# Key and value pages in another order on the load queue, and four tie steps moved between attention groups

## The chip, the cores and the metric

One core of a Trainium2 chip runs the whole program. The metric is device time in microseconds for one execution. Five engines work side by side, each in its own order: TensorE (PE, matmuls and transposes), VectorE (DVE), ScalarE (ACT), GpSimd (POOL) and SyncE (SP), which here issues nearly all the DMA transfers. Engines wait for each other only through semaphores.

## The reference

The reference is one inference layer with two token mixers and a feed-forward network, for a prompt of 1024 tokens and, beside it, for 8 sequences that each decode one token with 1024 cached keys. What matters for the change is the second mixer:

```python
score = einsum(iw, relu(einsum(iq, ik_all)))      # causal
_, idx = lax.top_k(score, topk)                   # 256 keys of each query
o = softmax(q . k_all[idx]) @ v_all[idx]          # 8 heads, 2 key heads
# decode: k_all, v_all = cache_k, cache_v [page_table], 8 pages of 128 rows each
mix = concat(rms_norm(out_a), rms_norm(out_b)) @ w_out
x = x + g1 * mix ;  x = x + g2 * (silu(h2 @ w_gate) * (h2 @ w_up)) @ w_down
```

The first mixer is a short convolution and a gated linear recurrence over time (`h_t = a_t h_(t-1) + b_t`), of 512 channels.

## The kernel before

Everything is laid out with 128 partitions; queries come in 8 tiles of 128 rows, and the recurrence's 512 channels are 4 tiles. The stages follow one another on TensorE: input projections (to about 330 us of the span), attention of the prompt (to about 470), decode attention (to about 500), the output projection in 24 groups (to about 610), the FFN (to the end).

**Attention of the prompt.** The loop variable `n` runs over 16 groups: tile `n // 2`, key head `n % 2`. Each engine has its own loop over `n`, with all of its work written out by hand. In step `n`, VectorE takes the reciprocal of the sums of group `n + 1` (`inverse`), masks four logit blocks of group `n + 2` (`masked`), places the result of group `n - 1` (`place`), and after that does whatever tables put on this step: `SCAN_AT` (the recurrence's four scans, at n = 8 to 13; the end of each raises `s_lh`), and `TIE_AT`. The masks of the selected keys must be finished before their tile is masked: for each of the tiles 5, 6, 7 and the decode rows a tie step of four parts resolves equal scores (`tie_step`: 0 compares, 1 is a prefix sum, 2 and 3 are combinations, the last one raises `s_kept`). `TIE_AT[t][step]` is the `n` at whose end VectorE does the part. GpSimd, in its loop, multiplies out the inverse diagonal (`inverse_diagonal`, L1146), turns finished masks into biases at the `n` of `CONVERT_AT` (`converted`, L1153) and, in every second step, splits the next query tile into a high and a low half (`q_stacked`, L1159 and L1161), which TensorE then transposes (L3223). Logits are L3236 and L3237, transposed probabilities L3247, values L3261.

**Pages.** The cached keys and values of the decode sequences come in 8 sets for each of the two, K0 to K7 and V0 to V7. `pages()` (L791) loads one set: it reads 8 page numbers into registers and issues 8 transfers of 64 KB (L796). The buffers lie on storage that is in use before: K1, K2, K0, and V4, V5, V0, V1 on tiles of the recurrence, which come free with `s_lh` 1 to 4; V6 and V7 on the tie steps' scratch (`s_kept` 8); V2 and V3 on the transposed probabilities (`s_hd`). All of it is issued by SyncE, in program order. Behind it stand `load_out(0)` to `(2)`, the first three units of w_out, which wait until TensorE has transposed the first key pages (`s_dkt`), as they use their storage (L757).

**Decode attention.** For each set b TensorE transposes its 8 pages (`turned_pages`, L3374), ScalarE copies the result (`page_keys_out(b)`, L1593) and TensorE multiplies (L3380). ScalarE's program between them is written out too:

```python
            page_keys_out(4)
            for n in range(LT):
                mix_high(1, n)
            high(U_OUT)
            act.wait_ge(s_gbc, 2)
            ...
            page_keys_out(5)
            high(U_OUT + 1)
            page_keys_out(6)
```

`high(U_OUT)` (L1651, its copy is L1382) waits for `load_out(0)` and makes the high half of the first w_out unit; GpSimd makes the low half (L1040). The output projection (L3427 to L3429) needs both; the values are multiplied (L3464) after its third group.

Of the kernel before, what the change touches and what calls it, by code (L numbers as in the profile page):

```python
# [100 lines left out]
KEYS_N, KEYS_STEP = 8, 4  # L101
F_TOPK = 0x43800000
KEY_CONSTS = (31, 16, 1, 65535, -1, -2147483648, 0x7FFFFFFF, 1 << 23, F_TOPK)
CONVERT_AT = (0, 2, 4, 6, 8, 11, 14)
EARLY_TIES = 3
EARLY_W = P * (FIRST_SEL + EARLY_TIES)
TIE_AT = ((0, 4, 5, 5), (6, 6, 7, 7), (8, 9, 10, 10), (12, 12, 13, 13))
LAST_CHUNKS = ((0, 256), (256, 256), (512, 256), (768, 264))
LAST_ORDER = (0, 3, 1, 2)
Y_ORDER = (0, 1, 7, 8, 6, 2, 3, 4, 5)  # L110
# [124 lines left out]
def build(nc, a, o):  # L235
    ctx = ExitStack()
    with ctx:
# [3 lines left out]
        def sem(name):  # L241
            return ctx.enter_context(nc.semaphore(name))
# [45 lines left out]
        def at(name, shape, off, dt=F32):  # L288
            return nc.alloc_sbuf_tensor_at(name, shape, dt, offset=off)
# [28 lines left out]
        C_OFF = (RP + 39328, Q5, Q5 + 16384, Q5)  # L318
        C_LEN = (KD * IQK * 4, 8192, 8192, 8192)
        craw = [at(f"craw{j}", [P, KD, w], C_OFF[j]) for j, (_, w) in enumerate(CHUNKS)]  # L320
        cL = [at(f"cL{j}", [P, KD, w], C_OFF[j], F32R) for j, (_, w) in enumerate(CHUNKS)]
        cH = [at(f"cH{j}", [P, KD, w], C_OFF[j] + C_LEN[j], F32R) for j, (_, w) in enumerate(CHUNKS)]

        score = at("score", [P, S_ALL], RP + 39328)
# [59 lines left out]
        kpg = [at(f"kpg{i}", [P, PG, P], RING + 4096 * slot) for i, slot in enumerate((2, 0, 1, 7, 3, 4, 5, 6))]  # L384
        vpg = [at(f"vpg{i}", [P, PG, P], off) for i, off in
               enumerate([Q5 + 8192, Q5 + 12288, IPG, IPG + 4096, Q5, Q5 + 4096, IPG + 8192, IPG + 12288])]
# [163 lines left out]
        s_ivp = [sem(f"index_then_v_pages_loaded{i}") for i in range(NPAIR)]  # L550
        s_pg = sem("k_pages_loaded")
# [128 lines left out]
        def _(sp):  # L680
# [110 lines left out]
            def pages(dst, name, ready, b):  # L791
                _, page = nc.values_load_multi_w_load_instructions(pt_sb[0:1, b * PG:(b + 1) * PG],
                                                                   engines=[mybir.EngineType.SP],
                                                                   min_val=0, max_val=NPOOL - 1)
                for g in range(PG):
                    sp.dma_start(dst[b][:, g, :],  # L796
                                 a[name][0][bass.ds(page[g], 1)].rearrange("a s k d -> (a s) (k d)")
                                 ).then_inc(ready, 16)
# [8 lines left out]
            sp.wait_ge(s_gx, 9)  # L807
            for b in (6, 3):
                pages(kpg, "cache_k", s_pg, b)
            for c, (key, value) in enumerate(((1, 4), (2, 5), (0, 0))):  # L810
                sp.wait_ge(s_lh, c + 1)
                pages(kpg, "cache_k", s_pg, key)
                pages(vpg, "cache_v", s_ivp[value // 2], value)
            sp.wait_ge(s_lh, LT)
            for b in (4, 5):
                pages(kpg, "cache_k", s_pg, b)
            pages(vpg, "cache_v", s_ivp[0], 1)
            sp.wait_ge(s_kept, NSEL)
            pages(vpg, "cache_v", s_ivp[3], 6)

            def load_out(g):
                n = g % KD
                load_unit(U_OUT + g, out_src[:, :, n * P:(n + 1) * P])

            for g in range(SLOTS):
                sp.wait_ge(s_dkt, g + 1)
                load_out(g)
            pages(vpg, "cache_v", s_ivp[3], 7)
            sp.wait_ge(s_hd, NG)
            sp.dma_start(xT[:, 0:3, :], spill[:, 0:3, :]).then_inc(s_spill, 16)  # L830
            for b in range(2, 4):
# [68 lines left out]
            for v in range(NST):  # L900
                if v + 2 < NST:
                    load_pair(v + 2)
                b = v // 4
# [85 lines left out]
        def _(pool):  # L989
# [148 lines left out]
            def inverse_diagonal(n):  # L1138

                s = GRP * (n % (AHEAD + 1))  # L1140
                pool.wait_ge(s_pn, n + 1)
                if n == 1:
                    pool.wait_ge(s_modk, ADA)
                if n >= 2:
                    pool.wait_ge(s_hd, n - 1)
                pool.tensor_tensor(pdg[n % 2][:], ident.unsqueeze(1).to_broadcast([P, GRP, P]),  # L1146
                                   pinv[:, s:s + GRP].unsqueeze(2).to_broadcast([P, GRP, P]), ALU.mult).then_inc(s_pdg, 1)

            def converted(n):
                i, m, w, off = SEL[n]  # L1150
                pool.wait_ge(s_kept, n + 1)
                sc = score[0:m, off:off + w]
                pool.tensor_scalar(sc, sc, -NEG, NEG, ALU.mult, ALU.add).then_inc(s_sel, 1)  # L1153
# [10 lines left out]
            for n in range(NG):  # L1164
                if n + 1 < NG:
                    inverse_diagonal(n + 1)
                if n in CONVERT_AT:
                    converted(CONVERT_AT.index(n))
                if n % NKV == 0 and n // NKV + 2 < NTT:
# [739 lines left out]
        def _(dve):  # L1909
# [374 lines left out]
            def tie_step(n, step):  # L2284
                i, m, w, off = SEL[n]
                thr = keyX[0:m, n:n + 1].bitcast(F32)
                sc = score[0:m, off:off + w]
                e, p = (eqb, preb) if n < EARLY_TIES else (late_eq, late_pre)
                e, p = e[0:m, 0:w], p[0:m, 0:w]
                if step == 0:  # L2290
                    V.tensor_scalar(e, sc, thr, None, ALU.is_equal)
                    dve.drain()
                elif step == 1:
                    V.tensor_tensor_scan(p, e, e, 0.0, ALU.add, ALU.max)
                    dve.drain()
                elif step == 2:
                    stt(e, p, cnt[0:m, n:n + 1], e, ALU.is_le, ALU.mult)
                    dve.drain()
                else:
                    stt(sc, sc, thr, e, ALU.is_gt, ALU.add)  # L2300
                    dve.drain().then_inc(s_kept, 1)
# [17 lines left out]
            def scan(c, part):  # L2319

                a, h = ga[c], conv_out(c)
                if part == 0:
                    dve.wait_ge(s_gx, 1 + LT + c + 1)
                    V.tensor_tensor(a[:, T:NTOK], a[:, T:NTOK], stT[:, c:32:4], ALU.mult)
                    V.tensor_tensor_scan(h[:, 0:T], a[:, 0:T], h[:, 0:T], 0.0, ALU.mult, ALU.add)
                    dve.drain()
                    return
                V.tensor_tensor(h[:, T:NTOK], h[:, T:NTOK], a[:, T:NTOK], ALU.add)
                V.tensor_copy(lasts[:, c:c + 1], h[:, T - 1:T])
                dve.drain()  # L2330
                V.tensor_copy(lasts[:, 4 + c:36:4], h[:, T:NTOK])
                V.tensor_tensor(gel[:, c, :], gel[:, c, :], h, ALU.mult)
                dve.drain().then_inc(s_lh, 1)
                if c == LT - 1:
                    V.tensor_copy(vnew[:], vt[0:NB, NTT, :])
# [114 lines left out]
            for n in range(NG):  # L2450
# [12 lines left out]
                for c, part in SCAN_AT.get(n, ()):  # L2463
                    scan(c, part)
                for t in range(len(TIE_AT)):
                    for step in range(4):
                        if TIE_AT[t][step] == n:
                            tie_step(EARLY_TIES + t, step)
# [1226 lines left out]
```

## Time and profile before

| | |
|---|---|
| Time, median of 3 | 1294.27 us (1292.5 to 1294.41) |
| The profiled execution | 1294.27 us, span 1292.3 us |
| Busy: TensorE | 1257.2 us, 97% of the span |
| Busy: VectorE, GpSimd, ScalarE | 850.3, 741.2, 669.6 us |
| TensorE on the chain that ended last | 80% |
| Mean DMA rate | 154 GB/s |

The span is the time from the first to the last instruction in the profile; the execution's own time is 2 us longer. An engine's busy time leaves out its waits. The chain that ended last is found from the last instruction backwards, at each step to whatever released it. In the timelines, an entry in square brackets is the idle time of the engine before the instruction and who ended it; "x8" says that eight equal ones are merged.

### The profile page before, as it was taken

Reading aid. Unit: us, or ns where it says so; the run is one execution under the profiler, and the core shown is the slowest. Engines: PE = TensorE matmul, PEld = TensorE weight load, DVE = VectorE, ACT = ScalarE, POOL = GpSimd, SP = SyncE. Lnnn points to the kernel's source line nnn. Section 1 sums busy time; section 2 is a strip of 40 time slices with the busy share of each in tenths; the row PEclk is TensorE's granted clock in tenths of the full one; section 3 lists DMA queues with packets and bytes.
Section 4 is the critical chain, followed back from the end, with each engine's and each line's share of the span. In section 5 each row is a group of like instructions: output and inputs, shape, how many; then the busy total and the mean of one; then the engine's idle time right before and its main releaser. Section 6 shows DMA issues by size and latency. Waiting matters only on the chain.

```text
span 1292.3 us, 25303 instructions
## 1 busy us (share of the span) xinstructions
PE 1257.2 (97%) x9537; PEld 1155.0 (89%) x9537; DVE 850.3 (66%) x1595; ACT 669.6 (52%) x1151; POOL 741.2 (57%) x477
## 2 busy tenths in 40 slices
PE   6999999989899999999999999999999999999998
PEld 4777999878676667999999999999999999999998
DVE  6777889887688958568963554455545553644595
ACT  5657888968877766455443333333333336211115
POOL 2242448990332103555787787887878857765620
PEclk9899999999899999999999999999999999999999
DMA  9722106532101236655212253432534269999633
GB/s 353 284 72 69 51 25 212 172 131 82 50 1 34 63 103 203 211 163 162 97 67 66 101 194 132 165 131 102 195 131 165 99 232 320 333 336 348 238 128 132
DMA packets 128298, 198.86 MB, mean 154 GB/s; under 512 B 16839, under 2 KB 100111, under 8 KB 117680
## 3 DMA queue, kind: packets, MB, share of 16 engines
q1 hardware_dynamic: 128032, 193.01, 43.6%
q10 hardware_dynamic: 144, 4.23, 0.8%
q8 instruction: 76, 1.25, 0.4%
q14 instruction: 46, 0.38, 0.1%
HBM read 144.07 MB, written 53.18 MB: 153 GB/s over the span
## 4 chain that ended last, share of the span: by engine, by line
PE 80%; DVE 6%; POOLq 3%; POOL 2%; DVEq 2%; ACT 2%; SPq 1%; issue 1%; DMA 1%; ACTq 0%
PE ps L3563 31%; PE ps L3583 15%; PE ps L3427 2%; PE ps L3247 2%; PE ps L3429 2%; PE ps L3428 2%; PE ps L3261 2%; PE ps L3115 2%; PE ps L3117 2%; PE ps L3116 2%; PE ps L3236 1%; DMA ada_part<-in_ada_w 1%; PE ps L3237 1%; PE ps L3153 1%; PE ps L3146 1%
## 5 line engine op out<-in xcount | busy, mean ns | idle before, releaser
L3583 PE MATMUL ps<-input,down_H 128*128 128x258 f32 x1120 | 180.1, 283 | 1.6 <-DVE acc L2836 1.5
L3583 PEld LDWEIGHTS ps<-input,down_H 128*128 128x128 f32 x1120 | 153.9, 190 | 2.2 <-issue 1.1
L3563 PE MATMUL ps<-comb,opH 128*128 128x258 f32 x960 | 154.4, 283 | 0.0
L1197 POOL TENSOR_TENSOR opL<-wsum,opH 128x512 fp32r<-128x512 f32 x80 | 124.9, 1570 | 32.7 <-ACT opH L1736 29.4
L1736 ACT CAST opH<-wsum 128x512 fp32r<-128x512 f32 x80 | 49.6, 621 | 168.8 <-POOLq L1185 89.1
L3563 PEld LDWEIGHTS ps<-comb,opH 128*128 128x128 f32 x960 | 131.8, 189 | 0.0
L3563 PE MATMUL ps<-h2H,opH 128*128 128x258 f32 x640 | 129.0, 283 | 0.5 <-DVE h2L L2693 0.5
L3563 PE MATMUL ps<-h2H,opL 128*128 128x258 f32 x640 | 129.1, 283 | 0.0
L3563 PE MATMUL ps<-h2L,opH 128*128 128x258 f32 x640 | 128.6, 282 | 0.0
L1040 POOL TENSOR_TENSOR wL<-wraw,wH 128x1024 fp32r<-128x1024 f32 x28 | 69.5, 2484 | 86.3 <-ACT wH L1382 85.8
L2836 DVE TENSOR_TENSOR acc<-ps,acc 128x516 f32<-128x516 f32 x112 | 76.5, 694 | 61.6 <-PE ps L3583 61.1
L1389 ACT ACTIVATE junk<-score,keyX 128x896 bf16<-128x896 f32 (+2 forms) x96 | 106.0, 1106 | 20.7 <-DVE keyX L2207 15.6
L1197 POOL TENSOR_TENSOR opL<-raw,opH 128x512 fp32r<-128x512 f32 x60 | 94.6, 1577 | 33.8 <-ACT opH L1736 33.8
L3583 PE MATMUL ps<-input,down_L 128*128 128x258 f32 x560 | 112.8, 283 | 0.0
L2136 DVE TENSOR_SCALAR_CACHE_REDUCE junk<-score,keyX 128x384 bf16<-128x384 f32 (+5 forms) x138 | 106.3, 826 | 0.3
L3563 PEld LDWEIGHTS ps<-h2H,opH 128*128 128x128 f32 x640 | 99.2, 189 | 0.7 <-issue 0.7
L3563 PEld LDWEIGHTS ps<-h2L,opH 128*128 128x128 f32 x640 | 99.1, 190 | 0.0
L3563 PEld LDWEIGHTS ps<-h2H,opL 128*128 128x128 f32 x640 | 99.0, 189 | 0.0
L3563 PE MATMUL ps<-comb,opL 128*128 128x258 f32 x480 | 96.9, 283 | 0.0
L3583 PEld LDWEIGHTS ps<-input,down_L 128*128 128x128 f32 x560 | 86.7, 190 | 0.0
L1146 POOL TENSOR_TENSOR inverse_diagonal<-consts,keyL 128x512 f32<-128x512 f32 x16 | 16.6, 1040 | 121.9 <-DVE attT L2371 79.0
L2765 DVE TENSOR_TENSOR staged<-gf,staged 128x1032 fp32r<-128x1032 f32 x35 | 58.9, 1682 | 36.6 <-ACT staged L1768 36.6
(526 smaller groups left out, 3523.6 us busy)
## 6 DMA issues: line engine op xcount, KB each, us to landing
down_inputs<-staged SPq DMA_DIRECT2D x35, 1032.0 KB, 4.6
input<-down_inputs SPq DMA_DIRECT2D x35, 1032.0 KB, 6.8
adb<-in_ada_w SPq DMA_DIRECT2D x8, 2048.0 KB, 8.4
wraw<-in_w_out SPq DMA_DIRECT2D x24, 512.0 KB, 4.6
raw<-in_w_gate SPq DMA_DIRECT2D x10, 1024.0 KB, 6.5
raw<-in_w_up SPq DMA_DIRECT2D x10, 1024.0 KB, 5.3
down_block<-in_w_down SPq DMA_DIRECT2D x5, 2048.0 KB, 10.7
ada_part<-in_ada_w SPq DMA_DIRECT2D x3, 2048.0 KB, 15.0
```

Of the source, the lines that this page charges most:

```text
L1040: pool.tensor_tensor(lo[:], raw_[:], hi[:].bitcast(F32), ALU.subtract).then_inc(s_wL, 1)
L1197: pool.tensor_tensor(opL[g % OPS][:], operand(v, p), opH[g % OPS][:].bitcast(F32), ALU.subtract).then_inc(s_wL, 1)
L1389: ins = A(junk[0:m, off:off + w], score[0:m, off:off + w], ACT.Sign, scale=-1.0, bias=keyXs[r % 2][0:m, n:n + 1].bitcast(F32), accum_out=c ...
L1736: nc.scalar.copy(opH[g % OPS][:], operand(v, p)).then_inc(s_wH, 1)
L2136: V.tensor_scalar(junk[0:m, to:to + w], score[0:m, off:off + w], thr[0:m, n:n + 1].bitcast(F32), 0.0, op, ALU.add, accum_out=cnt[0:m, n:n ...
L2765: V.tensor_tensor(stg[n % 2][:, :, 1, :], down_input(b, p), stg[n % 2][:, :, 0, :].bitcast(F32), ALU.subtract).then_inc(s_aL, 1)
L2836: V.tensor_tensor(two(acc[p][:, m, :]), ps[:, 2 * m:2 * m + 2, 0:HC], two(acc[p][:, m, :]), ALU.add).then_inc(s_dne, 1)
L3115: mm(dst, act_h, cH[j][:, k, :], start=(k == 0), stop=False)
L3116: mm(dst, act_h, cL[j][:, k, :], start=False, stop=False)
L3117: ins = mm(dst, act_l, cH[j][:, k, :], start=False, stop=(k == KD - 1))
L3563: ins = mm(ps[:, sum_bank(v, p) + h, 0:HC], weight[s][:, k, :], token[:, k, h * HC:(h + 1) * HC], start=begins, stop=ends, skip_group_chec ...
L3583: ins = mm(ps[:, 2 * m + h, 0:HC], weight[:, f, cc], tok[:, f, part, h * HC:(h + 1) * HC], start=(f == 0 and weight is hi and part == 0), ...
```

## The change

Two tables move work between the steps of the attention loop. In `TIE_AT`, the parts of the first entry (the 768-wide tile) go from steps 0, 4, 5, 5 to 0, 2, 3, 4, and the first part of the second entry (896 wide) from 6 to 5. In `CONVERT_AT`, the fourth conversion goes from 6 to 5. On SyncE the V sets no longer stand between the waits for the recurrence's tiles: V4 and V5 are issued after `s_kept`, V0 after K4 and K5, V7 before the loads of w_out and no longer behind them.

```diff
-CONVERT_AT = (0, 2, 4, 6, 8, 11, 14)
+CONVERT_AT = (0, 2, 4, 5, 8, 11, 14)
-TIE_AT = ((0, 4, 5, 5), (6, 6, 7, 7), (8, 9, 10, 10), (12, 12, 13, 13))
+TIE_AT = ((0, 2, 3, 4), (5, 6, 7, 7), (8, 9, 10, 10), (12, 12, 13, 13))
@@ SyncE
             for b in (6, 3):
                 pages(kpg, "cache_k", s_pg, b)
-            for c, (key, value) in enumerate(((1, 4), (2, 5), (0, 0))):
+            for c, b in enumerate((1, 2, 0)):
                 sp.wait_ge(s_lh, c + 1)
-                pages(kpg, "cache_k", s_pg, key)
-                pages(vpg, "cache_v", s_ivp[value // 2], value)
+                pages(kpg, "cache_k", s_pg, b)
             sp.wait_ge(s_lh, LT)
             for b in (4, 5):
                 pages(kpg, "cache_k", s_pg, b)
-            pages(vpg, "cache_v", s_ivp[0], 1)
+            for b in range(2):
+                pages(vpg, "cache_v", s_ivp[b // 2], b)
             sp.wait_ge(s_kept, NSEL)
-            pages(vpg, "cache_v", s_ivp[3], 6)
+            for b in (6, 7, 4, 5):
+                pages(vpg, "cache_v", s_ivp[b // 2], b)
...
             for g in range(SLOTS):
                 sp.wait_ge(s_dkt, g + 1)
                 load_out(g)
-            pages(vpg, "cache_v", s_ivp[3], 7)
             sp.wait_ge(s_hd, NG)
             sp.dma_start(xT[:, 0:3, :], spill[:, 0:3, :]).then_inc(s_spill, 16)
             for b in range(2, 4):
                 pages(vpg, "cache_v", s_ivp[b // 2], b)
```

## Rows read from the trace of the kernel before

**Rows 1.** The chain of waits, in order of time: start us, us, what.

```profile
497.02 3.76 PE ps L3380 x12
...
514.98 1.88 PE ps L3464 x64
...
657.89 395.47 PE ps L3563 x3288
```

**Rows 2.** TensorE's timeline: start us, us, engine, line, operation, out<-in, idle before it.

```profile
353.13 0.66 PE L3223 MATMUL ps<-consts,stk 128*128 128x128 f32 x4
...
364.90 0.66 PE L3223 MATMUL ps<-consts,stk 128*128 128x128 f32 x4 [0.55 <-POOL stk L1161]
...
470.33 1.09 PE L3374 MATMUL ps<-consts,kpg 128*128 128x128 f32 x8
...
492.98 1.09 PE L3374 MATMUL ps<-consts,kpg 128*128 128x128 f32 x8
```

**Rows 3.** GpSimd's timeline, same columns.

```profile
351.05 0.61 POOL L1159 CAST stk<-qk 128x512 fp32r<-128x512 f32 x1
351.81 1.27 POOL L1161 TENSOR_TENSOR stk<-qk,stk 128x512 fp32r<-128x512 f32 x1
...
361.47 1.95 POOL L1159 CAST stk<-qk 128x512 fp32r<-128x512 f32 x1
...
490.79 2.71 POOL L1040 TENSOR_TENSOR wL<-wraw,wH 128x1024 fp32r<-128x1024 f32 x1 [36.18 <-ACT wH L1382]
```

**Rows 4.** The SyncE queue's timeline, neighbouring issues of one kind merged.

```profile
440.29 5.22 SPq L796 DMA_DIRECT2D kpg<-in_cache_k  x8
448.30 3.94 SPq L796 DMA_DIRECT2D vpg<-in_cache_v  x8
455.03 11.02 SPq L796 DMA_DIRECT2D kpg<-in_cache_k  x16
468.83 10.68 SPq L796 DMA_DIRECT2D vpg<-in_cache_v  x16
479.61 2.58 SPq L757 DMA_DIRECT2D wraw<-in_w_out  x3
...
492.57 10.66 SPq L796 DMA_DIRECT2D vpg<-in_cache_v  x16
503.28 2.70 SPq L757 DMA_DIRECT2D wraw<-in_w_out  x3
```

**Rows 5.** ScalarE's timeline.

```profile
489.66 1.04 ACT L1382 CAST wH<-wraw 128x1024 fp32r<-128x1024 f32 x1
...
491.83 1.01 ACT L1593 COPY kbT<-ps 128x1024 f32<-128x1024 f32 x1
...
507.68 1.05 ACT L1382 CAST wH<-wraw 128x1024 fp32r<-128x1024 f32 x1 [2.80 <-DMA wraw<-in_w_out]
```

**Rows 6.** VectorE's timeline.

```profile
351.10 0.18 DVE L2365 RECIPROCAL keyL<-psum_r 128x4 f32<-128x4 f32 x1 [1.02 <-ACT lg L1520]
...
360.70 2.32 DVE L2294 TENSOR_TENSOR_SCAN late_pre<-late_eq 128x768 f32<-128x768 f32 x1
...
368.39 1.02 DVE L1913 SCALAR_TENSOR_TENSOR score<-score,keyX,late_eq 128x768 f32<-128x768 f32 x1
...
447.05 1.23 DVE L2332 TENSOR_TENSOR gel<-gel,xr 128x1032 f32<-128x1032 f32 x1
...
449.88 1.27 DVE L1913 SCALAR_TENSOR_TENSOR score<-score,keyX,late_eq 8x1025 f32<-8x1025 f32 x1
```

**Rows 7.** The three w_out loads issued between 478 and 484 us.

```profile
DMA to landing us min/median/max: 4.5/6.5/7.5
```

**Rows 8.** Busy time by stretch, with granted clock, DMA share and GB/s last.

```profile
32.00:36.00 4.00, 0.91 (x6) 0.23 (x9) 2.53 (x8) 1.66 (x4) 2.62 (x10) 0.65 1.05 409
36.00:40.00 4.00, 4.00 (x21) 1.71 (x14) 3.05 (x6) 2.16 (x5) 2.78 (x9) 0.50 1.05 381
40.00:44.00 4.00, 4.00 (x33) 3.81 (x32) 3.53 (x6) 2.38 (x4) 1.49 (x4) 0.99 1.07 316
```

## The prediction

> **What bounds the kernel now.** I read the page first, for the bound of the whole: TensorE is busy for almost the whole span, and the other engines for about half to two thirds of it. Then the chain of waits over the stretch that the diff touches, about 330 to 530 us. There the reader is to see that the chain is TensorE nearly all the way: the logits of the last pages (497.02 + 3.76), directly behind them, at 500.78, the first output projection, and after 657.89 one run of FFN matmuls with nothing else in it [rows 1]. So from 500 us to the end a microsecond lost on TensorE is not won back. Only between 340 and 370 us does the chain go round through VectorE, GpSimd and back, for instance where TensorE's query transposes at 353.13 start as soon as GpSimd's last piece (351.81 + 1.27 = 353.08) is there [rows 2, 3]. Third, the SyncE queue, since most of the diff is an order of issues on it [rows 4]. Last, ScalarE's rows around 490 us, for who needs what that queue loads [rows 5].
>
> **What a set of pages costs SyncE.** A call of pages() is eight 64 KB transfers. Eight issues take 3.94 us where nothing is waited for, and the next set starts 2.8 us after the last issue: 448.30 + 3.94 = 452.24, the next at 455.03 [rows 4]; in that gap the queue reads the eight page numbers. Three sets without a wait between them (448.30 to 468.83) give 6.84 us per set. Two sets at 468.83 take 10.68, so 6.74. The queue executes in order, so a set that is put in front of a wait costs everything behind it 6.8 us, however small its data are.
>
> **Edit 1, the pages in another order.** The counted work is the same: 64 K and 64 V transfers. What changes is what stands between two waits.
>
> Before, the sets V4, V5 and V0 ride in the gaps of the wait for the scans of the recurrence (the semaphore s_lh), while the queue has nothing else to do. The last scan's product (L2332 at 447.05 + 1.23, and a drain) is ready at 448.3 [rows 6]. After it come, before: what is left of V0, then K4, K5, V1, V6, and the first three loads of w_out at 479.61 [rows 4]. V7 stands behind those loads.
>
> After: V4, V5 and V0 are gone from those gaps. K0's set, at the latest at its old place (440.29, 5.22 us long, so done by 445.5), ends ahead of 448.3. The queue then idles until s_lh is 4. From 448.3 on it must issue K4, K5, V0, V1, V6, V7, V4, V5: eight sets, and only then load_out(0), (1), (2). The two other waits among them cost nothing: the last tie step, 449.88 + 1.27 = 451.2 [rows 6], is done when the queue comes to V6 at about 478, and the pages that load_out waits for are transposed by then. First issue 448.3 + 2.8 = 451.1; V5 starts seven sets later, 451.1 + 7 x 6.84 = 499.0, and ends at 502.9. So load_out(0) is issued at 503.0 instead of 479.61, 23.4 us later.
>
> Who waits for it: ScalarE converts this unit (high(U_OUT), L1651) at 489.66. Before, the load had landed at about 484.1 (issue + 4.5, the shortest landing of that stretch [rows 7]), so it had some 5.5 us to spare. After, the earliest start is 503.0 + 4.5 = 507.5, hence 17.8 us late. ScalarE is in order too, and behind L1651 stands page_keys_out(5) (491.83) with the later ones, for which TensorE waits before it transposes page 6 (492.98) [rows 2, 5]. So this isn't a late weight alone: TensorE stops at about 493.0 and goes on at 510.8. Nothing covers that: VectorE and GpSimd wait for the same chain. After that the old rhythm runs again, and the second and third load don't add to it (the three issues took 2.58 us together, and ScalarE wants each some microseconds after the one before). GpSimd's low half of the first unit (490.79 + 2.71 before) ends near 511.3, ahead of the first output projection at about 518.5. Term: **+17.8 us**, bounds 17.0 (sets of 6.74, landing 4.4 as from 503.28 to 507.68 [rows 4, 5]) and 21 (landing 7.5).
>
> What gets earlier earns nothing. K4 and K5 come 4 us sooner, but page 0 is transposed at 470.33 right behind other TensorE work, when the old last K page (issued by 466.05) had landed [rows 2, 4]. V7 off the path behind load_out shortens the queue's tail (V2 and V3 from 492.57 to 503.24, load_out(3) at 503.28): that tail now starts at 505.6 and has load_out(3) at 519.4, 16 us later, less than TensorE's delay. The values are first multiplied at 514.98 [rows 1], 14 us behind the start of the first output projection, so V2 and V3 are in time as well.
>
> **The clock after the pause.** TensorE would pause for 17 us. Where it paused early in the kernel, the granted clock was 0.65 in 32 to 36 us, 0.50 in 36 to 40 and 0.99 after 40 [rows 8]: it had dropped to the lower level (1.2 GHz) in a stretch in which TensorE did 0.9 us of work in 4, and it stayed there through the 4 us of full work that followed. Behind the new pause comes transposing and logits work that TensorE itself bounds. Five microseconds at half the clock cost about half of that (5, because the level may come back late in a fifth microsecond): **+2.4 us**, bounds 0 (other work hides it) and 3.4 (half of the 6.8 us that the low level lasted in all, 0.7 of the stretch from 32 to 36 and all of the next).
>
> **Edit 2, the tie steps.** TIE_AT moves four steps of the 768-wide tile and one of the 896-wide: the scan from n = 4 (360.70, 2.32 us) to n = 2, one SCALAR_TENSOR_TENSOR (about 1.0) from n = 5 to n = 3, the last (368.39, 1.02) to n = 4, and the first compare of the next tile from n = 6 to n = 5. No instruction is added.
> - At n = 2 VectorE is free from 350.1 until it has to take the reciprocal at 351.10, after 1.02 us of idling [rows 6]. A 2.3 us scan makes that 1.4 us late. On GpSimd, which at that moment prepares the next query (351.05 and 351.81), the same scan costs time too: beside it at n = 4 the copy L1159 took 1.95 us and not 0.61 [rows 3], so +1.3, up to 2.3 if GpSimd loses the whole scan. TensorE takes up the query at once, so both delays, side by side, give **+1.5**.
> - At n = 4 this goes away. TensorE's wait for the query there was 0.55 us (364.90 [rows 2]), the rest of it is behind TensorE's own work: **-0.55**.
> - The steps at n = 3, 4 and 5 fall where VectorE idles or the scan was. CONVERT_AT moves one GpSimd instruction from n = 6 to n = 5, where GpSimd has no query to prepare. **0**.
> - Sum +1.0; bounds -0.55 (idle moments of the chain take the move) and +2.3.
>
> The Trainium skill, page SBUF — State Buffer, section SBUF: two separate sides, says that GpSimd and a VectorE instruction with two inputs in SBUF exclude each other on a shared port pair, the later one blocked until the first is over. The trace agrees: the copy that began at 361.47 ended at 363.42, behind the scan's end at 363.02. By that rule the move to n = 2 would hold GpSimd's three instructions back to 352.4, and the place would cost 2.0 instead of 1.5, the whole sum 0.5 more.
>
> **Sum.** 17.8 + 2.4 + 1.0 = 21.2. The profiled execution took 1294.27 us with a span of 1292.3, and is the median of the runs shown: 1294.27 + 21.2 = **1315.5 us**.
>
> **Rivals.**
> - *The stall as forecast* (86%): 1310 to 1320.
> - *Only the weight is late* (5%): if page_keys_out did not stand behind the blocked conversion, only the first projection would wait, for 503.0 + 4.5 + 1.0 (ScalarE) + 2.7 (GpSimd) = 511.2 instead of 500.8: +10.4, near 1305. The order of ScalarE's rows (489.66, then 491.83) speaks against it.
> - *A slower queue* (4%): K0's set took 5.22 us instead of 3.94 (440.29 [rows 4]). If half of the eight sets did so, load_out(0) would be another 5.1 us late: 1320.6, and 1325.7 for all. The sets of V0, K4, K5, V1 and V6 took 3.94 to 4.1.
> - *Not slower* (5%): the sets issue fast enough. The load must be issued by 489.66 - 4.5 = 485.2; eight sets in 485.2 - 448.3 = 36.9 us means 4.6 us per set. The issues alone take 3.94, so the 2.8 us between sets would have to shrink to 0.7, if page numbers were read ahead while the queue waits. Then only the ties remain: 1293.7 to 1296.6, likeliest 1295.3. Against it: behind the issues without a wait in between, the gap was 2.8 each time [rows 4].
>
> **How the numbers follow.** A change of 0.2% (2.6 us) is about what a measurement of this kernel can tell from none. The likeliest case gives 1315.5. Its low end is 17.0 + 0 - 0.55 = 16.5 (1310.7), its high end 21 + 3.4 + 2.3 = 26.7 (1321.0). The range of 1309 to 1320 leaves out the rivals below and the last of the high end, under 2 in 10. Slower holds 0.94, within 0.2% 0.04, faster 0.02, which takes the n = 4 gain and a luckier timing of the waits.
>
> **What would show it.** Right: eight sets without a gap on SyncE from 451 to 503; a wait of ScalarE's L1382 for the DMA of w_out, of some 17 us; TensorE idle from about 494 to 511, a granted clock near 0.5 for about 5 us behind it; from 520 us on everything shifted alike. At n = 2 a stretched L1159 or L1161 on GpSimd, at n = 4 none. Wrong: load_out(0) issued before 486, or page_keys_out(5) not behind the wait, or a TensorE pause that ends at the full clock.

## The result, and the profile after

The change makes the kernel slower: 1315.68 us in the median of 4 runs (1315.45 to 1318.39) against 1294.05 us for the kernel before (4 runs, 1292.5 to 1294.41). The ratio is 1.0174, with a 95% interval of 1.0156 to 1.0192, so 20 to 25 us. The forecast was 1315.5.

The profiled execution of the changed kernel took 1317.77 us with a span of 1315.7, so it is 2.1 us above the median of its kernel, while that of before lay at its median. The two profiles therefore differ by 23.4 us in span and not by 21.6. Instructions (25303) and busy times are the same as before within 2 us on each engine: nothing was added, the time is waiting.

The SyncE queue first (start us, us, what, neighbouring equal issues merged). It answers to [rows 4]:

```profile
451.59 12.94 SPq L796 DMA_DIRECT2D kpg<-in_cache_k  x16
467.32 39.21 SPq L796 DMA_DIRECT2D vpg<-in_cache_v  x48
506.63 2.67 SPq L757 DMA_DIRECT2D wraw<-in_w_out  x3
...
524.40 2.61 SPq L757 DMA_DIRECT2D wraw<-in_w_out  x3
```

The eight sets run without a wait. Their first issue is at 451.59, and the first load of w_out goes out at 506.63, where it went at 479.61 before.

ScalarE's timeline, to be held against [rows 5]:

```profile
511.11 1.04 ACT L1382 CAST wH<-wraw 128x1024 fp32r<-128x1024 f32 x1 [20.84 <-DMA wraw<-in_w_out]
...
513.28 1.01 ACT L1593 COPY kbT<-ps 128x1024 f32<-128x1024 f32 x1 [0.15 <-issue]
...
528.73 1.05 ACT L1382 CAST wH<-wraw 128x1024 fp32r<-128x1024 f32 x1 [0.78 <-DMA wraw<-in_w_out]
```

The conversion of the first unit waits 20.84 us for the load (landing 4.5 us after its issue), and the key copy L1593 comes behind it, at 513.28 and no longer 491.83. TensorE, against [rows 2]:

```profile
354.29 0.66 PE L3223 MATMUL ps<-consts,stk 128*128 128x128 f32 x4 [1.37 <-POOL stk L1161]
...
365.43 0.66 PE L3223 MATMUL ps<-consts,stk 128*128 128x128 f32 x4
```

```profile
470.85 1.09 PE L3374 MATMUL ps<-consts,kpg 128*128 128x128 f32 x8
...
514.44 1.97 PE L3374 MATMUL ps<-consts,kpg 128*128 128x128 f32 x8 [20.88 <-ACT kbT L1596]
...
523.77 0.45 PE L3427 MATMUL ps<-mixH,wH 128*128 128x384 f32 x1
```

Three things are to be seen. TensorE waits for the query at 354.29 (1.37 us) and not at 365.43, as before at 364.90 and not at 353.13. At page 0 (470.85) it is half a microsecond late. At page 6 it waits 20.88 us, for ScalarE's key copy, and then the same eight transposes take 1.97 us instead of 1.09. The first projection follows at 523.77, 23.06 us later than before (500.71 in TensorE's own timeline, which [rows 1] has as 500.78). Hardly anything comes after that.

The chain of waits of the changed kernel (start us, us, what) now runs through the queue where it had been TensorE's all the way:

```profile
503.60 0.33 SPq L796
506.63 4.46 DMA wraw<-in_w_out
```

From there it goes on through ScalarE's conversion at 511.11 to TensorE's transposes at 514.44.

The granted clock in two-microsecond stretches (the column before the last two), answering to [rows 8]:

```profile
494.00:496.00 2.00, 0.00 (x0) 0.00 (x0) 0.00 (x0) 0.00 (x0) 0.00 (x0) 1.00 0.04 11
496.00:498.00 2.00, 0.00 (x0) 0.00 (x0) 0.00 (x0) 0.00 (x0) 0.00 (x0) 0.84 0.26 76
498.00:500.00 2.00, 0.00 (x0) 0.00 (x0) 0.00 (x0) 0.00 (x0) 0.00 (x0) 0.50 0.46 124
514.00:516.00 2.00, 1.56 (x8) 1.56 (x8) 2.00 (x3) 1.34 (x3) 1.17 (x2) 0.50 0.97 403
516.00:518.00 2.00, 2.00 (x5) 0.55 (x5) 2.00 (x1) 1.56 (x4) 1.76 (x1) 0.54 0.97 351
518.00:520.00 2.00, 2.00 (x13) 1.25 (x11) 1.73 (x4) 0.37 (x1) 0.00 (x0) 1.00 0.61 147
```

It is 1.00 at first without any work, half (1.2 GHz) from 498 us, still half when the work is back at 514.4, and full again from 518: some 3.6 us of work at the lower level.

### The profile page after: what moved, and what is told of

Its sections match the earlier page's. It is cut to its first block, busy times and chain, and to the rows that moved or that the text cites. A ratio compares the mean times of both kernels' runs of the same rounds, so it can differ in the third digit from the quotient of the medians.

```text
span 1315.7 us, 25303 instructions
## 1 busy us (share of the span) xinstructions
PE 1259.1 (96%) x9537; PEld 1156.0 (88%) x9537; DVE 852.2 (65%) x1595; ACT 670.1 (51%) x1151; POOL 740.5 (56%) x477
## 4 chain that ended last, share of the span: by engine, by line
PE 70%; DVE 8%; SPq 5%; ACT 4%; POOLq 3%; issue 3%; DVEq 2%; POOL 2%; DMA 1%; ACTq 1%
PE ps L3563 30%; PE ps L3583 14%; SPq L796 2%; PE ps L3427 2%; ACT junk L1389 2%; PE ps L3429 2%; PE ps L3428 2%; PE ps L3247 2%; PE ps L3261 2%; PE ps L3236 1%; PE ps L3237 1%; SPq L792 1%; DMA ada_part<-in_ada_w 1%; DVE junk L2136 1%; PE ps L3153 1%
## 5 line engine op out<-in xcount | busy, mean ns | idle before, releaser
L1389 ACT ACTIVATE junk<-score,keyX 128x896 bf16<-128x896 f32 (+2 forms) x96 | 106.0, 1106 | 20.6 <-DVE keyX L2207 15.6
```

Source lines behind the costliest of these rows:

```text
L1389: ins = A(junk[0:m, off:off + w], score[0:m, off:off + w], ACT.Sign, scale=-1.0, bias=keyXs[r % 2][0:m, n:n + 1].bitcast(F32), accum_out=c ...
```

## Experiments

All were timed against the kernel before on the same chip. Its median was 1294.1 to 1294.7 us in those comparisons.

Executions of one kernel differ by 2 to 5 us, and a good part of that lies ahead of the stretch in which the orders on the queue differ in cost. In the profiled executions TensorE comes to the first key pages (page 0, the first transposes of L3374) between 468.25 and 473.85 us. The latest of them had a granted clock of 0.57 from 268 to 272 us, where the kernel before had 1.00. So the stretch from page 0 to the end of the span compares two profiles better than their whole times do:

| Kernel | Page 0 at, us | From there to the end, us | Above before |
|---|---|---|---|
| before | 470.33 | 822.0 | |
| the changed kernel | 470.85 | 844.9 | 22.9 |
| the ties alone | 470.68 | 822.4 | 0.4 |
| the queue order alone | 468.25 | 844.8 | 22.8 |
| one set more ahead | 470.36 | 823.2 | 1.2 |
| two sets more ahead | 468.30 | 833.7 | 11.7 |
| conversions behind the key copies | 473.85 | 841.5 | 19.5 |
| the fourth conversion as well | 470.37 | 836.5 | 14.5 |
| loads ahead of V7, V4 and V5 | 470.58 | 841.2 | 19.3 |
| the same, fourth conversion moved | 470.59 | 837.4 | 15.4 |
| one read for two sets | 471.02 | 837.5 | 15.6 |
| the scan at n = 3 | 468.52 | 821.9 | -0.1 |

### The ties alone

```diff
 (kernel before)
-CONVERT_AT = (0, 2, 4, 6, 8, 11, 14)
+CONVERT_AT = (0, 2, 4, 5, 8, 11, 14)
-TIE_AT = ((0, 4, 5, 5), (6, 6, 7, 7), ...
+TIE_AT = ((0, 2, 3, 4), (5, 6, 7, 7), ...
```

> The kernel before with the two tables of the change and its old queue order. Queue theory (the page sets ahead of the w_out loads carry the loss): the ties are worth only what TensorE shows between 340 and 370 us in the changed kernel: its wait for the query at 354.29 is 1.37 us, and the one at 364.90 is gone; from 390 us on that stretch is 0.5 us late. So 1294.1 + 0.5 = 1294.6, between 1294.1 and 1295.1, first w_out load at about 480. Rival (the ties carry a good part, through GpSimd held back by VectorE's scans): +3 us or more, 1297 and above.

Measured: 1295.08 us, ratio 1.0005 (0.9996 to 1.0014), the same within what the runs tell. The trace is finer. TensorE's timeline, first of this kernel, then of the kernel before:

```profile
344.13 0.41 PE L3236 MATMUL ps<-kT,qT 128*128 128x384 f32 x1 [0.38 <-DVE nb L2358]
...
354.10 0.66 PE L3223 MATMUL ps<-consts,stk 128*128 128x128 f32 x4 [1.38 <-POOL stk L1161]
```

```profile
470.68 1.09 PE L3374 MATMUL ps<-consts,kpg 128*128 128x128 f32 x8
```

```profile
344.46 0.41 PE L3236 MATMUL ps<-kT,qT 128*128 128x384 f32 x1 [0.38 <-DVE nb L2358]
```

From the logits at 344.13 to page 0 it takes 126.55 us; before, from 344.46 to 470.33 [rows 2], 125.87. So the tables cost 0.68 us on TensorE, and no more. With the queue order alone (next) that stretch is 125.87 again.

### The queue order alone

```diff
 (changed kernel)
-CONVERT_AT = (0, 2, 4, 5, 8, 11, 14)
+CONVERT_AT = (0, 2, 4, 6, 8, 11, 14)
-TIE_AT = ((0, 2, 3, 4), (5, 6, 7, 7), ...
+TIE_AT = ((0, 4, 5, 5), (6, 6, 7, 7), ...
```

> The changed SyncE order with the old two tables. Queue theory: all but 0.5 us of the loss, +21 us, about 1315.2 (1314 to 1317); the first load of w_out issued between 502 and 506.5, ScalarE's wait for it 17.5 to 21 us, and at n = 4 TensorE's 0.55 us wait for the query back. Rival (ties and queue need each other, the later scans delaying the queue's own waits): under +15 us.

Measured: 1316.68 us, ratio 1.0166 (1.0153 to 1.018). ScalarE's and TensorE's rows in its profiled execution (1315.03 us):

```profile
507.47 1.04 ACT L1382 CAST wH<-wraw 128x1024 fp32r<-128x1024 f32 x1 [19.78 <-DMA wraw<-in_w_out]
```

```profile
510.80 1.97 PE L3374 MATMUL ps<-consts,kpg 128*128 128x128 f32 x8 [19.83 <-ACT kbT L1596]
...
521.15 0.45 PE L3427 MATMUL ps<-mixH,wH 128*128 128x384 f32 x1
```

Nearly the whole loss is the queue's. The load was issued at 502.91 here and at 506.63 in the changed kernel's profile, with the same order on the queue: 2.6 us of that were there at page 0 already, and the eight sets took 53.9 us in one and 55.0 in the other. The shorter pause earned nothing in this execution. From page 6 to the first projection it takes 10.35 us here, where it took 9.33 in the changed kernel and 7.73 before, as the granted clock was still 0.50 from 514 to 516 us, up to 5.2 us behind the pause. From page 0 to the end the two kernels are within 0.1 us of each other.

### One set more ahead of the loads

```diff
 (kernel before)
             pages(vpg, "cache_v", s_ivp[3], 6)
+            pages(vpg, "cache_v", s_ivp[3], 7)
...
                 load_out(g)
-            pages(vpg, "cache_v", s_ivp[3], 7)
```

> The kernel before with one thing changed: V7's set stands ahead of the three loads of w_out and not behind them. Queue theory: a set costs 6.7 us on the queue, so load_out(0) goes from 479.6 to 486.3 and lands at about 490.9, against 489.66 when ScalarE wants it: slack of 5.5 us used up, +1.3 us, 1295.4 (1294.6 to 1296.6). Rival (the loss grows with each set from the first on, with no slack): +6.7, 1300.8. Rival (the loss is only there when the recurrence's gaps go unused, whatever stands ahead of the loads): no change.

Measured: 1295.56 us, ratio 1.0006 (0.9997 to 1.0015). The interval doesn't part 1.3 from nothing, the trace does. SyncE, ScalarE and TensorE:

```profile
468.87 17.43 SPq L796 DMA_DIRECT2D vpg<-in_cache_v  x24
486.40 2.54 SPq L757 DMA_DIRECT2D wraw<-in_w_out  x3
```

```profile
490.69 1.04 ACT L1382 CAST wH<-wraw 128x1024 fp32r<-128x1024 f32 x1 [0.90 <-DMA wraw<-in_w_out]
```

```profile
494.01 1.09 PE L3374 MATMUL ps<-consts,kpg 128*128 128x128 f32 x8 [0.95 <-ACT kbT L1596]
```

One set moves the load from 479.61 to 486.40, 6.8 us, and TensorE pays 0.95: the rest was slack. A growth of 6.7 us (1300.8) is excluded. Eight transposes at the full 1.09 us say that the clock stayed up over this pause.

### Two sets more ahead of the loads

```diff
 (kernel before)
             for c, (key, value) in enumerate(((1, 4), (2, 5), (0, 0))):
                 sp.wait_ge(s_lh, c + 1)
                 pages(kpg, "cache_k", s_pg, key)
-                pages(vpg, "cache_v", s_ivp[value // 2], value)
+                if value != 4:
+                    pages(vpg, "cache_v", s_ivp[value // 2], value)
...
             pages(vpg, "cache_v", s_ivp[3], 6)
+            pages(vpg, "cache_v", s_ivp[3], 7)
+            pages(vpg, "cache_v", s_ivp[2], 4)
```

(V7 behind the loads is taken out, as above.)

> The kernel before with two sets put ahead of the three loads: V7, and V4 taken out of its gap of the recurrence. Queue theory: load_out(0) at about 493, landed at 497.6, ScalarE 8 us late, TensorE pauses 8 us and its clock falls, 1.6 us more as in the changed kernel: +9.6, 1303.7 (1302 to 1306). Rival (no slack): +13.5, 1307.6. Rival (the clock stays up because the pause is short): +8, 1302.

Measured: 1304.07 us (1303.91 to 1306.24), ratio 1.0077 (1.0064 to 1.009), so about +10 (9.5 between the medians). TensorE:

```profile
499.70 1.97 PE L3376 MATMUL ps<-consts,kpg 128*128 128x128 f32 x8 [6.99 <-ACT kbT L1598]
...
510.04 0.44 PE L3429 MATMUL ps<-mixH,wH 128*128 128x384 f32 x1
```

A pause of 6.99 us, and then the 1.97 us that the transposes took in the changed kernel too: the granted clock is 0.50 here as well when the work is back. To the first projection it takes 10.34 us, so the lower level cost 2.6.

The first load goes out at 491.91 us, in an execution that was 2.0 us ahead of before's at page 0. Counted from page 0, the load goes out 6.8 us later than before with one set more, 14.3 with two, and 26.5 in the changed kernel, and TensorE waits 0.95, 6.99 and 20.88 us. With two sets it had lost another 1.7 us shortly ahead of the pause, at a granted clock of 0.50 from 482 to 484 us, which its wait does not contain (the logits ahead of page 4, six matmuls, took 3.69 us and not 1.99). So the first 5.6 to 5.8 us are free, much as the forecast had it with 5.5, and from there on it is a microsecond for each.

### ScalarE converts the first units behind the key copies

```diff
 (changed kernel)
                 mix_high(1, n)
-            high(U_OUT)
             act.wait_ge(s_gbc, 2)
...
             page_keys_out(5)
-            high(U_OUT + 1)
             page_keys_out(6)
...
             for n in range(LT + 2, KD):
                 mix_high(0, n)
-            high(U_OUT + 2)
+            for u in range(3):
+                high(U_OUT + u)
```

> The changed kernel, but ScalarE converts the three first units of w_out behind the last page_keys_out and not between them. The loads are as late as before this edit (issued at 503 to 506.6). Theory (ScalarE's order turns a late weight into a stop of the key chain): TensorE now runs on to the end of the key logits near 501, and waits there for the first unit: landed 511.1 + 1.0 ScalarE + 2.4 GpSimd = 514.5, so about 13.3 late instead of 21.4, with the clock low behind it (+1.6): total +15, about 1309 (1307 to 1311), 6 to 7 us below the changed kernel. Rival (the late load bounds anyway, ScalarE's order does not matter): 1315.7 as before.

Measured: 1316.25 us, ratio 1.0159 (1.0145 to 1.0174). A miss: no gain of 6 to 7 us. This is the profiled execution that is late at page 0 already, by 3.0 us against the changed kernel's; from page 0 to the end it takes 841.5 us against 844.9. So the traces show a gain of 3.4 us where the medians show none, and either is well short of what was expected. TensorE's waits and ScalarE's:

```profile
515.47 0.69 PE L3426 MATMUL ps<-mixH,wH 128*128 128x384 f32 x1 [11.19 <-POOL wL L1040]
```

```profile
544.88 0.69 PE L3470 MATMUL ps<-consts,pvS 128*128 128x128 f32 x2 [4.26 <-DVEq L2597]
```

```profile
530.62 1.05 ACT L1382 CAST wH<-wraw 128x1024 fp32r<-128x1024 f32 x1 [11.30 <-DMA wraw<-in_w_out]
531.57 1.75 ACT L1611 CAST mixH<-attT 128x384 fp32r<-128x384 f32 x4
```

The first half went as expected. TensorE ran on to the end of the key logits and waited only 11.19 us for the first unit. But the next three loads stand behind the same queue. ScalarE waited 11.30 us for the fourth, with mix_high(1, 4 to 7) behind it (L1611 at 531.57), VectorE waited for those, and TensorE for VectorE's copy of the decode values (4.26 us). The granted clock fell behind either stop (0.50 in the stretches from 508 and again from 546 to 548 us). Neither wait is in TensorE's timeline of before. In the changed kernel this second stop lay just behind the first (ScalarE still waits 0.78 us at 528.73), so removing one uncovered the other.

### The fourth conversion moved as well

```diff
 (kernel of the experiment above)
-            high(U_OUT + 3)
             for n in range(LT, KD):
                 mix_high(1, n)
-            high(U_OUT + 4)
+            high(U_OUT + 3)
             for n in range(LT):
                 mix_high(2, n)
             for n in range(LT, KD):
                 mix_high(2, n)
+            high(U_OUT + 4)
```

> The kernel with the conversions behind the keys, and ScalarE's fourth conversion moved as well, behind mix_high(1, 4 to 7) (the fifth behind mix_high(2, ...)). Why the first move gained nothing, as its trace has it: TensorE ran on and waited 11.2 us for the first unit, but later waited another 4.3 us for VectorE's copy of the decode values, which stood behind mix_high(1, ...) on ScalarE, and that behind the wait of 11.3 us for the fourth load. Theory (two stops of the same kind, the second uncovered when the first is softened): the 4.3 us go, about 1312 (1310.5 to 1313.5). Rival (the w_out weights themselves bound, order does not matter): no change, 1316.

Measured: 1310.36 us (1308.93 to 1312.42), ratio 1.0129 (1.0112 to 1.0146). TensorE's only waits in its profile between 486 and 560 us:

```profile
512.50 0.69 PE L3426 MATMUL ps<-mixH,wH 128*128 128x384 f32 x1 [11.70 <-POOL wL L1040]
```

```profile
537.98 0.44 PE L3426 MATMUL ps<-mixH,wH 128*128 128x384 f32 x1 [0.36 <-POOL wL L1040]
```

The 4.26 us are gone, and with them the second stretch at the lower clock. The time has fallen by 5.9 us between the medians and by 5.0 from page 0 to the end; it lies just below the expected range. So ScalarE's order does turn a late weight into a stop of the key chain, as forecast, but at two places.

### The loads ahead of V7, V4 and V5

```diff
 (changed kernel)
-            for b in (6, 7, 4, 5):
-                pages(vpg, "cache_v", s_ivp[b // 2], b)
+            pages(vpg, "cache_v", s_ivp[3], 6)
...
                 load_out(g)
+            for b in (7, 4, 5):
+                pages(vpg, "cache_v", s_ivp[b // 2], b)
             sp.wait_ge(s_hd, NG)
```

> The changed kernel, but the three first loads of w_out go ahead of V7, V4 and V5, right behind V6. Queue theory: the loads are issued near 483 to 485 and ScalarE does not wait for them; but the three sets, then V2 and V3, now stand ahead of the next three loads: V3 is issued to the end at about 522, landed at 524, where TensorE wants it at 515, and load_out(3) at about 522.5 lands at 527, its halves are ready at 530 where TensorE wants them at about 519.5. The pause moves behind the third group: +10.5, with 1.6 for the clock about +12: 1306 (1303 to 1308). Rival (the pause was all of the loss, and after the first three loads there is room): 1294.5 to 1296.

Measured: 1313.92 us, ratio 1.0154 (1.0137 to 1.0171): neither 1306 nor 1295. TensorE's waits, and ScalarE's:

```profile
523.58 3.64 PE L3465 MATMUL ps<-vpg,dpT 128*32 128x128 f32 x64 [8.34 <-DMA vpg<-in_cache_v]
...
530.13 0.45 PE L3428 MATMUL ps<-mixH,wH 128*128 128x384 f32 x1 [0.45 <-POOL wL L1041]
...
540.82 0.69 PE L3472 MATMUL ps<-consts,pvS 128*128 128x128 f32 x2 [6.21 <-DVEq L2599]
```

```profile
526.55 1.04 ACT L1383 CAST wH<-wraw 128x1024 fp32r<-128x1024 f32 x1 [21.41 <-DMA wraw<-in_w_out]
```

The wait for V3's pages and the fourth unit at 530.13 came as written down. What was left out is the 21.41 us wait of ScalarE with mix_high(1, ...) behind it, and TensorE's 6.21 us for it: the same second stop.

### The same, with the fourth conversion moved

The edit is this one together with the move of `high(U_OUT + 3)` and `high(U_OUT + 4)` shown above.

> The kernel with the three loads ahead of V7, V4, V5, and the same move of the fourth and fifth conversions. Its trace had TensorE waiting 8.3 us for V3's pages, 0.5 us for the fourth unit, and 6.2 us for VectorE's copy, behind mix_high(1, ...) that stood behind a 21.4 us wait of ScalarE for the fourth load. Theory: the 6.2 us go and the 8.3 stay, 1307.7 (1306 to 1309). Rival: no change, 1313.9.

Measured: 1309.35 us (1307.07 to 1309.96), ratio 1.011 (1.0093 to 1.0127). That is slightly above the expected range. In its profile TensorE waits 10.00 us for V3, where 8.3 were expected, and 1.50 for the fourth unit, and not for VectorE's copy:

```profile
525.48 3.64 PE L3465 MATMUL ps<-vpg,dpT 128*32 128x128 f32 x64 [10.00 <-DMA vpg<-in_cache_v]
...
538.62 0.44 PE L3428 MATMUL ps<-mixH,wH 128*128 128x384 f32 x1 [1.50 <-POOL wL L1041]
```

So the place of the loads within the queue decides where TensorE stands still. That it stands still in both places fits what the two orders have in common: V4 and V5 are issued behind the last scan, and no longer in the gaps before it.

### One read of page numbers for two sets

```diff
 (changed kernel)
+            def both(b):
+                _, page = nc.values_load_multi_w_load_instructions(...)
+                for dst, name, ready in ((kpg, "cache_k", s_pg), (vpg, "cache_v", s_ivp[b // 2])):
+                    for g in range(PG):
+                        sp.dma_start(dst[b][:, g, :], a[name][0][bass.ds(page[g], 1)]...).then_inc(ready, 16)
...
             for b in (4, 5):
-                pages(kpg, "cache_k", s_pg, b)
+                both(b)
...
-            for b in (6, 7, 4, 5):
+            for b in (6, 7):
                 pages(vpg, "cache_v", s_ivp[b // 2], b)
```

> The changed kernel, with the page numbers of sequences 4 and 5 read once for K and V: K4, V4 and K5, V5 are issued from one read each. Same transfers, same eight sets ahead of the loads of w_out, two reads fewer. Queue theory (2.8 of a set's 6.8 us are the reads, and SyncE does them one after the other): load_out(0) 5.6 us earlier, total 1310.1 (1309 to 1311.5). Rival (the transfers or their landing set the pace of the queue): no change, 1315.7.

Measured: 1310.45 us (1308.46 to 1311.61), ratio 1.0122 (1.0105 to 1.0139). SyncE and TensorE:

```profile
451.76 4.29 SPq L806 DMA_DIRECT2D kpg<-in_cache_k  x8
456.15 3.69 SPq L806 DMA_DIRECT2D vpg<-in_cache_v  x8
...
473.50 25.62 SPq L796 DMA_DIRECT2D vpg<-in_cache_v  x32
499.22 2.40 SPq L757 DMA_DIRECT2D wraw<-in_w_out  x3
```

```profile
506.76 1.97 PE L3384 MATMUL ps<-consts,kpg 128*128 128x128 f32 x8 [13.03 <-ACT kbT L1606]
```

V4 (456.15) follows K4 without the 2.8 us gap. The load goes out 47.5 us after the first issue, not 55.0. The two reads are 5.6 us of that, and most of the rest is that the slow single issues among the 64 were less slow in this execution. TensorE waits 13.03 us, and 5.2 us of the loss between the medians, or 7.3 from page 0 to the end, are back with the same transfers. What fills the queue is SyncE's own instructions, the reads of the page numbers among them, not the data.

### The scan at n = 3

```diff
 (kernel before)
-TIE_AT = ((0, 4, 5, 5), ...
+TIE_AT = ((0, 3, 4, 5), ...
```

> The kernel before with the 768-wide tile's parts at n = 0, 3, 4, 5: the prefix scan at the end of n = 3, where GpSimd has no query to prepare. Theory (the scan costs at n = 2 mainly through GpSimd, held back while VectorE reads two inputs): no stretched copy or conversion on GpSimd at that place, TensorE's waits for the query at n = 3 and n = 5 both near zero; VectorE's reciprocal 1 us late, partly hidden: 1293.9, within 0.5 us of before and of the changed tables. Rival (it is VectorE's lateness alone, not GpSimd's): the same 1.2 us appear at n = 3 as did at n = 2, 1295.2 or more.

Measured: 1293.81 us, ratio 0.9992 (0.9983 to 1.0001), not told from the kernel before. TensorE, GpSimd and VectorE:

```profile
343.27 0.41 PE L3236 MATMUL ps<-kT,qT 128*128 128x384 f32 x1 [0.38 <-DVE nb L2358]
...
351.94 0.66 PE L3223 MATMUL ps<-consts,stk 128*128 128x128 f32 x4
...
363.09 0.66 PE L3223 MATMUL ps<-consts,stk 128*128 128x128 f32 x4
```

```profile
468.52 1.09 PE L3374 MATMUL ps<-consts,kpg 128*128 128x128 f32 x8
```

```profile
349.17 0.62 POOL L1153 TENSOR_SCALAR score<-score 128x512 f32<-128x512 f32 x1
```

```profile
353.95 1.77 DVE L2294 TENSOR_TENSOR_SCAN late_pre<-late_eq 128x768 f32<-128x768 f32 x1
```

From 343.27 to page 0 takes 125.25 us, 0.62 less than before. From the query at n = 3 to the one at n = 5 it is 11.15 us (before 364.90 - 353.13 = 11.77), without any wait at either. The scan takes 1.77 us, with no GpSimd work beside it. VectorE's reciprocal is late here too (355.79 us, 0.7 later than before when counted from the logits), and TensorE does not feel it. What the scan cost at n = 2 was GpSimd's time: there L1153, beside the scan, took 1.94 us, as GpSimd and VectorE in the changed kernel show:

```profile
350.21 1.94 POOL L1153 TENSOR_SCALAR score<-score 128x512 f32<-128x512 f32 x1
352.21 0.61 POOL L1159 CAST stk<-qk 128x512 fp32r<-128x512 f32 x1
```

```profile
349.84 1.90 DVE L2294 TENSOR_TENSOR_SCAN late_pre<-late_eq 128x768 f32<-128x768 f32 x1
```

## Why the prediction was right, and where its steps were off

**The queue, right; its pace slightly off.** Sets without a gap from 451 on, the loads behind them, ScalarE stopped with the key copies behind it, TensorE stopped at page 6: all as forecast. The stop was forecast as 17.8 us, with bounds of 17.0 and 21; in the profile it is 20.9. The difference is the time of the eight sets: 55.0 us from the first issue to the load's, where 6.84 us per set gave 51.9. In other executions profiled it was 53.9 (queue order alone), 53.2 (conversions behind the key copies) and 53.5 (the fourth as well). Most single issues take 0.33 us, but three of these 64 took 0.77, 1.82 and 1.60. These three are 3.2 us above the usual, which is the whole difference; in the other executions three issues, at about the same places, are 1.4 to 2.1 us above. The row of K0's set (5.22 us for eight issues, [rows 4]) had shown one such, and the sum spread it over none of the others; the rival of a slower queue held it, at 4%, and 3.1 of the 5.1 us of its smaller price came in. The landing, 4.5 us, was exact.

**The clock, 1.6 to 2.6.** Forecast 2.4, measured 523.77 - 514.44 = 9.33 us against 500.71 - 492.98 = 7.73 us for the same work: 1.6. The lower level lasted 3.6 us of work here and not five. But the same stretch took 10.35 us with the queue order alone, 10.34 with two sets more and 9.77 (506.76 to 516.53) with one read for two sets: 2.6, 2.6 and 2.0. So the term was not mis-sized; it varies by a microsecond from one execution to the next.

**The ties, smaller.** Forecast +1.0, measured +0.68 on TensorE. At n = 2 it was +1.3 (from the logits at 344.3 to the query at 354.29) against 1.5, and at n = 4 -0.63 against -0.55. The Trainium skill's rule of the shared port pair (SBUF — State Buffer, SBUF: two separate sides) fits what happened at n = 2: L1153 began 0.4 us behind the scan and ended at 352.15, 0.4 us behind the scan's end of 351.74. It was the conversion that was held, the copy and the subtraction behind it kept their 0.61 and 1.26 us. The scan was shorter than assumed (1.90, not 2.32, which is what it took at n = 4 with GpSimd's work begun beside it), so the place cost 1.3 us, less than the 2.0 that the rule gave with the longer scan.

**The sum.** 20.9 + 1.6 + 0.7 = 23.2 of the 23.4 us between the two spans. The median of the runs lies 21.6 above before. The mechanism was right; that 1315.5 met the median within 0.2 us is luck. In the profiled execution two terms were 0.8 and 0.3 us too large and the queue 3.1 too small, and the four executions behind the median spread over 2.9 us. Why the median lies lower than the profile is not shown. A quicker queue alone does not explain it: the profile of the queue order alone had eight sets quicker by 1.1 us, and from page 0 to the end it was as long as this one. The 2.7 us between those two executions lie almost wholly ahead of page 0 (470.85 against 468.25).

**What the forecast had wrong in kind.** It gave the tail of the queue 1 to 2 us of room ("16 us later, less than TensorE's delay") and did not look for who stands behind the fourth load, which went out 21.1 us later (524.40 against 503.28). The rival "only the weight is late" was priced at 1305. Its condition was made true in an experiment, and the time was 1316.25, with that second stop as part of it. Even with both conversions moved it was 1310.36: the waits were then 12.1 us, near the 10.4 of the price, and most of the rest is the ties and the lower clock, which the price left out. The price of that rival was wrong by 5 us or more, even though its chance was rightly small. Transfers that came earlier earned nothing, as forecast.

## What to carry to other kernels

A transfer's place in an issuing queue costs what the instructions ahead of it cost that queue, here 6.8 us for 512 KB in eight pieces with looked-up addresses, although each piece had landed some 1.8 us after its issue. Count the sets between the last wait that the queue really sits in and the first load that somebody needs, and fill the waits before it, as the old order did. When an in-order engine converts a weight between two pieces of another chain, a late weight stops that chain; and if such a place is mended, look for the next one before pricing the gain.

## What the runs showed of the hardware

- A single 64 KB issue on SyncE mostly takes 0.33 us. In each of the four profiles with the same eight sets in a row, three of the 64 took 0.5 to 1.8, and the eight sets took 53.2 to 55.0 us.
- After a pause of 0.95 us TensorE's eight transposes took 1.09 us, after pauses of 6.99, 13.0, 19.8 and 20.9 us always 1.97. The stretch from these transposes to the first projection was longer by 2.6, 2.0, 2.6 and 1.6 us in that order, so a longer pause did not cost more clock than one of 7 us.
- The granted clock also fell without a pause. With two sets more ahead it was 0.81 from 480 to 482 us and 0.50 from 482 to 484, although TensorE had been busy for 5.91 of the 6 us before; with the same work the kernel before kept 1.00. That cost this one profile 1.7 us.
